# Wider gate and up pieces, and more places for the first expert job of an MoE trunk

## What was changed

- Gate and up pieces after chunk 0 hold one block of 128 input rows by 1024 columns (two chunks), where they held two blocks by 512 columns. The contiguous run in HBM is 4 KB for them, as for down pieces, and was 2 KB. The chunks are now computed in pairs (kinds `gates` and `ups`, eight pieces each), with other PSUM banks and another order of the pieces, in narrow and wide jobs.
- The first job's own places are 16 where they were 13: a new buffer `low_slots` of 12 KB a partition holds its pieces 0 to 2, which are loaded ahead of the branch weights of layer 1's mixer. The 12 KB are taken from the scratch of the dynamic transfers, which goes to 4 KB.
- 13 of the 16 places are used a second time in the first job, by the piece 44 places later, once the first piece was multiplied.
- Filler matmuls (`keep_busy`) ahead of the routing are 8 and 4 where they were 6 and 3.

```diff
+AGAIN = 44
-ONCE = [("ex", 0, (15, 16))] + [("parts", n, (23 + 2 * n, 24 + 2 * n)) for n in range(4)] + [("jT", 0, (37, 38)), ("y", 0, (40,))]
+ONCE_GROUPS = [("low", 0, (0, 1, 2)), ("ex", 0, (18, 19))]
+ONCE_GROUPS += [("parts", n, (26 + 2 * n, 27 + 2 * n)) for n in range(4)] + [("jT", 0, (40, 41)), ("y", 0, (43,))]
+ONCE = [(name, k, r, tuple(n + AGAIN for n in r if n + AGAIN < FFE)) for name, k, r in ONCE_GROUPS]
...
+def expert_chunks(n):
+    kinds = [("gate", 0), ("up", 0)]
+    for p in range(n // 2):
+        kinds += [("gates", p), ("down", 2 * p - 1), ("ups", p)] if p else [("gates", p), ("ups", p)]
+        kinds.append(("down", 2 * p))
     kinds += [("down", n - 2), ("down", n - 1)]
+    order, at = [], 0
+    for kind, c in kinds:
+        pieces = KT if kind in ("gates", "ups") else 4
+        order.append((kind, c, at, pieces))
+        at += pieces
+    return order
...
 def narrow_pieces(n):
+    out = [(kind, 0, q) for q in range(4) for kind in ("gate", "up")]
+    for p in range(n // 2):
+        out += [(kind, p, k) for k in range(KT) for kind in ("gates", "ups")]
+        out += (down_pieces(2 * p - 1) if p else []) + down_pieces(2 * p)
+    return out + down_pieces(n - 2) + down_pieces(n - 1)
...
+        low_slots = sb("low_slots", [P, 3, PIECE])
...
+            def once_free(g, i, u):
+                name, k, places = ONCE[g][:3]
+                if u:
+                    sp.wait_ge(s["n_used"], places[i] + 1)
+                elif name == "low":
+                    return
+                elif name == "ex":
                     sp.wait_ge(s["w_used"], EX0 - 8)
...
+                    elif kind in ("gates", "ups"):
+                        cols = slice(COLS * (2 * c + 1), COLS * (2 * c + 3))
+                        src = (gate if kind == "gates" else up)[:, q:q + 1, cols]
...
+                if layer:
+                    expert(0, 0, range(3))
                 for half in range(2):
                     k_major(w_branch_a[layer], u + half, COLS * half, COLS)
...
                 if layer:
-                    expert(0, 0, range(4))
+                    expert(0, 0, range(3, 7))
...
-            expert(0, 0, range(4, FFE))
+            expert(0, 0, range(7, FFE))
...
-            keep_busy(6)
+            keep_busy(8)
...
             def job(j, w):
...
+                    if kind == "gates" and c:
+                        pe.wait_ge(s["silu_done"], D0 + NCX * w + 2 * c + 1)
+                    if kind == "ups":
+                        pe.wait_ge(s["act_done"], D0 + NCX * w + 2 * c + 1)
+                        if c == 0:
+                            pe.wait_ge(s["aT_lo_done"], T0 + NCX * w + 1)
...
+                        elif kind in ("gates", "ups"):
+                            row_piece(m, q, q == 0, [[w_banks(kind[:-1], 2 * c + 1 + h) for h in range(2)]],
+                                      jT_hi, jT_lo, 1, w)
...
+                def gates_ups(p, k):
+                    sources = raw_piece("gates", p, k), raw_piece("ups", p, k)
+                    for h in range(2):
+                        for n, src in enumerate(sources):
+                            ins = mm((B1, B0)[h][NARROW * n:NARROW * (n + 1), :], x_narrow[:, k, :],
+                                     src[:, COLS * h:COLS * (h + 1)], start=(k == 0), stop=True,
+                                     skip_group_check=True)
...
                 pe.wait_ge(s["n_x_ready"], i + 1)
+                for q in range(4):
+                    gate_up(q)
+                for p in range(NCX // 2):
+                    if p:
+                        pe.wait_ge(s["n_act_done"], NCX * i + 2 * p + 1)
+                    elif behind == "wide":
                         pe.wait_ge(s["spread_ready"], j)
+                    for k in range(KT):
+                        gates_ups(p, k)
+                        if k < 2 and p:
+                            turn_act(2 * p - 1 + k)
+                        elif k == 1:
+                            turn_act(0)
...
+                    for c in (2 * p - 1, 2 * p) if p else (0,):
+                        downs(c)
...
-            keep_busy(3)
+            keep_busy(4)
...
-    nc = bacc.Bacc("TRN2", target_bir_lowering=False, num_devices=1)
+    nc = bacc.Bacc("TRN2", target_bir_lowering=False, num_devices=1, dynamic_dma_scratch_size=4096)
```

More of the change, by code:

```diff
@@ L83, in ffn_order, with down_pieces @@
     return order, at
[L86 to L93, removed]
-    kinds += [("down", n - 2), ("down", n - 1)]
-    return [(kind, c, 4 * i, 4) for i, (kind, c) in enumerate(kinds)]
-def narrow_pieces(n):
[L100 to L106, removed]
+def expert_chunks(n):
[3 more added lines that the diff above has]
+        kinds.append(("down", 2 * p))
+    kinds += [("down", n - 2), ("down", n - 1)]
+    order, at = [], 0
[4 more added lines that the diff above has]
+    return order
+def down_pieces(c):
+    return [("down", c, q) for q in range(4)]
+def narrow_pieces(n):
+    out = [(kind, 0, q) for q in range(4) for kind in ("gate", "up")]
[3 more added lines that the diff above has]
+    return out + down_pieces(n - 2) + down_pieces(n - 1)
 def is_narrow(j):
@@ L330, in program @@
         assert len(RING_SLOTS) == RING and RING_SLOTS[RAW0] == ("raw", 0)
-        once = {r: (g, i) for g, (name, k, places) in enumerate(ONCE) for i, r in enumerate(places)}
+        once = {r: (g, i, u) for g, (name, k, *uses) in enumerate(ONCE) for u, places in enumerate(uses)
+                for i, r in enumerate(places)}
         ring_of_first = {r: n for n, r in enumerate(r for r in range(FFE) if r not in once)}
@@ L348, in once_slot @@
         def once_slot(r):
-            g, i = once[r]
-            name, k, places = ONCE[g]
+            g, i, u = once[r]
+            name, k = ONCE[g][:2]
+            if name == "low":
+                return low_slots[:, i, :]
             if name == "parts":
@@ L393, in wait_first_loaded @@
             if r in once:
-                g = once[r][0]
-                eng.wait_ge(once_loaded[g], 16 * len(ONCE[g][2]))
+                g, i, u = once[r]
+                eng.wait_ge(once_loaded[g], 16 * sum(len(places) for places in ONCE[g][2:3 + u]))
             else:
@@ L404, in program @@
         assert n == FFD
-        expert_order = expert_pairs(len(EXPERT_W))
-        assert 4 * len(expert_order) == FFE and len(EXPERT_W) % 2 == 1
+        expert_order = expert_chunks(len(EXPERT_W))
+        assert sum(n for kind, c, at, n in expert_order) == FFE and len(EXPERT_W) % 2 == 1
         def ends(order):
@@ L419, in turns, with chunk_turns, chunk_ends, w_banks @@
             return at
[L421 to L425, removed]
-            return at
+        def chunk_turns(order):
+            at_of = {(kind, c): start for kind, c, start, n in order}
+            at = {0: at_of["gates", 0] + 1}
+            for p in range(1, (len(at_of) + 1) // 2):
+                if ("gates", p) in at_of:
+                    at[2 * p - 1] = at[2 * p] = at_of["gates", p] + 1
+            last = max(c for kind, c in at_of if kind == "down")
+            at[last - 1] = at_of["down", last - 2] + 1
+            at[last] = at_of["down", last - 1]
+            return at
+        def chunk_ends(order):
+            at = {}
+            for kind, c, start, n in order:
+                if kind in ("gates", "ups"):
+                    at[kind[:-1], 2 * c + 1] = at[kind[:-1], 2 * c + 2] = start + n - 1
+                else:
+                    at[kind, c] = start + n - 1
+            return at
+        def w_banks(kind, c):
+            if c == 0:
+                return B4 if kind == "gate" else B5
+            return ((B0, B1) if kind == "gate" else (B4, B5))[(c + 1) % 2]
+        def turn_bank(c):
+            return (B6, B7)[c % 2] if c else B4
         def load_pair_count(eng):
@@ L431, in load_pair_count, with n_bank @@
             return eng.value_load(pair_count[0:1, 0:1], min_val=PAIRS, max_val=PAIRS + MORE_PAIRS)
+        def n_bank(c):
+            return (B0, B1)[c % 2] if c else B5
         narrow_order = narrow_pieces(len(EXPERT_W))
@@ L558, in expert @@
                         src = down[:, 4 * c + q:4 * c + q + 1, :]
+                    elif kind in ("gates", "ups"):
+                        cols = slice(COLS * (2 * c + 1), COLS * (2 * c + 3))
+                        src = (gate if kind == "gates" else up)[:, q:q + 1, cols]
                     else:
                         src = (gate if kind == "gate" else up)[:, 2 * q:2 * q + 2, COLS * c:COLS * (c + 1)]
-                    dst = expert_slot(r, j == 0).rearrange("p (k n) -> p k n", k=1 if kind == "down" else 2)
+                    dst = expert_slot(r, j == 0).rearrange("p (k n) -> p k n", k=2 if kind in ("gate", "up") else 1)
                     if j == 0 and r in once:
-                        once_free(once[r][0])
+                        once_free(*once[r])
                         sp.dma_start(dst, src).then_inc(once_loaded[once[r][0]], 16)
```

(121 more changed lines are left out.)

18 lines of the change are left out of this document (8 added, 10 removed).

## What the kernel has to compute

```python
def swiglu(h, wg, wu, wd):
    return (jax.nn.silu(h @ wg) * (h @ wu)) @ wd

def moe_swiglu(h, router_w, wg, wu, wd):
    logits = (h @ router_w).astype(jnp.float32)
    top_val, top_idx = lax.top_k(logits, TOP_K)          # 2 of 8
    top_w = jax.nn.softmax(top_val, axis=-1)
    gates = jnp.sum(jax.nn.one_hot(top_idx, N_EXPERTS, dtype=jnp.float32) * top_w[..., None], axis=-2).astype(h.dtype)
    y = jnp.zeros_like(h)
    for e in range(N_EXPERTS):
        y = y + gates[..., e:e + 1] * swiglu(h, wg[e], wu[e], wd[e])
    return y

def reference(...):
    for layer in range(DEPTH):                           # 2
        h = rms_norm(x, mix_norm_g[layer])
        x = x + hybrid_mixer(h, rel_bias, ...)
        h = rms_norm(x, ffn_norm_g[layer])
        if layer % 2 == 0:
            x = x + swiglu(h, dense_w_gate[j], dense_w_up[j], dense_w_down[j])
        else:
            x = x + moe_swiglu(h, router_w[j], expert_w_gate[j], expert_w_up[j], expert_w_down[j])
    return x
```

## Where the time went without the edit

| | |
|---|---|
| time, median of 3 runs | 1426.55 us (1426.37 to 1427.56) |
| the profiled execution, time / span | 1429.34 us / 1427.5 us |
| PE busy | 1398.3 us (98%) |
| DVE / ACT busy | 796.8 us (56%) / 665.0 us (47%) |
| HBM read | 452.69 MB, 318 GB/s over the span |
| q1, the loads' queue | 203376 packets, 452.50 MB |
| chain that ended last | PE 87%, DMA 5%, DVE 3%, ACT 3% |
| DMA in the 40 slices | 9545537555445367999999999999999999999997 |

### One profiled run, no edit

One profiled execution on the slowest core, in us unless ns is written; L12 is line 12 of the kernel. 1 busy time (PEld: TensorE's weight loads), 2 busy tenths in 40 slices (PEclk: granted clock), 3 DMA queues, 4 the chain that ended last, 5 costly groups with the idle time before them and its releaser, 6 DMA issues.

```text
span 1427.5 us, 19337 instructions
## 1 busy us (share of the span) xinstructions
PE 1398.3 (98%) x6875; PEld 956.5 (67%) x6875; DVE 796.8 (56%) x1130; ACT 665.0 (47%) x894; POOL 10.3 (1%) x22
## 2 busy tenths in 40 slices
PE   8999999999999999999999999998999999999997
PEld 8887888888898878634325788434788434788432
DVE  5878675554568786321113998213998313998211
ACT  7647565444466665300003787103787203787200
POOL 2000000000000000000000000000000000000000
PEclk9999999999999999899999999999999999999999
DMA  9545537555445367999999999999999999999997
GB/s 354 198 148 179 175 129 252 181 179 198 139 169 201 120 235 267 349 374 409 411 412 411 410 411 411 411 412 409 410 411 411 411 412 410 409 411 411 409 410 283
DMA packets 204398, 455.05 MB, mean 319 GB/s; under 512 B 12872, under 2 KB 15184, under 8 KB 204304
## 3 DMA queue, kind: packets, MB, share of 16 engines
q1 hardware_dynamic: 203376, 452.50, 83.5%
q0 software_dynamic: 752, 1.23, 0.4%
q10 hardware_dynamic: 176, 0.07, 0.0%
HBM read 452.69 MB, written 1.06 MB: 318 GB/s over the span
## 4 chain that ended last, share of the span: by engine, by line
PE 87%; DMA 5%; DVE 3%; ACT 3%; SPq 1%; issue 1%; DVEq 0%; ACTq 0%
PE pA L673 47%; PE pA L1181 15%; PE pB L673 9%; PE pA L1191 7%; DMA raw<-expert_w_gate_dram 3%; PE pB L697 2%; PE pB L1096 1%; SPq L568 1%; PE pB L1200 1%; DVE w_lo L1660 1%; DMA raw<-expert_w_down_dram 1%; ACT w_hi L1291 1%; PE pA L697 1%; DMA last_slots<-expert_w_up_dram 1%; PE pB L1122 1%
## 5 line engine op out<-in xcount | busy, mean ns | idle before, releaser
L1660 DVE TENSOR_TENSOR w_lo<-raw,w_hi 128x1024 fp32r<-128x1024 f32 x232 | 277.3, 1221 | 78.4 <-ACT w_hi L1291 73.2
L1291 ACT ACTIVATE w_hi<-raw 128x1024 fp32r<-128x1024 f32 x232 | 241.5, 1059 | 98.4 <-PE pA L673 54.0
L1605 ACT ACTIVATE ex_act<-pA 64x512 f32<-64x512 f32 x35 | 20.6, 589 | 340.6 <-PE pA L1181 340.6
L673 PE MATMUL pA<-w_hi,jT_hi 128*128 128x512 f32 x336 | 135.0, 402 | 9.6 <-DVE w_lo L1660 9.6
L673 PE MATMUL pA<-w_hi,jT_lo 128*128 128x512 f32 x336 | 133.1, 396 | 0.0
L673 PE MATMUL pA<-w_lo,jT_hi 128*128 128x512 f32 x336 | 133.0, 396 | 0.0
L2183 DVE TENSOR_TENSOR ex_act<-pA,ex_act 64x512 f32<-64x512 f32 x35 | 24.3, 694 | 169.6 <-ACT ex_act L1605 169.6
L2174 DVE COPY act_narrow<-pB 128x256 f32<-128x256 f32 x35 | 14.8, 424 | 183.3 <-PE pB L1200 183.3
L1181 PE MATMUL pA<-raw,x_narrow 128*64 128x512 f32 x420 | 99.6, 597 | 2.3 <-DMA raw<-expert_w_up_dram 2.2
L1181 PE MATMUL pA<-more,x_narrow 128*64 128x512 f32 x288 | 96.5, 616 | 1.7 <-DVE x_narrow L2167 0.9
L1660 DVE TENSOR_TENSOR early_lo<-raw,early_hi 128x1024 fp32r<-128x1024 f32 x62 | 74.6, 1221 | 34.6 <-ACT early_hi L1291 34.5
(11 more groups left out here) (430 smaller groups left out, 2735.3 us busy)
## 6 DMA issues: line engine op xcount, KB each, us to landing
raw<-expert_w_down_dram SPq DMA_DIRECT2D x111, 512.0 KB, 11.8
raw<-expert_w_up_dram SPq DMA_DIRECT2D x88, 512.0 KB, 12.6
raw<-w_in_dram SPq DMA_DIRECT2D x43, 1024.0 KB, 5.0
raw<-expert_w_gate_dram SPq DMA_DIRECT2D x83, 512.0 KB, 11.7
more<-expert_w_down_dram SPq DMA_DIRECT2D x66, 512.0 KB, 11.1
more<-expert_w_up_dram SPq DMA_DIRECT2D x55, 512.0 KB, 11.3
more<-expert_w_gate_dram SPq DMA_DIRECT2D x47, 512.0 KB, 11.0
last_slots<-expert_w_gate_dram SPq DMA_DIRECT2D x41, 512.0 KB, 10.7
```

Of the source, the lines that this page charges most:

```text
L673: ins = mm(o, r if swap else l, l if swap else r, start=first and n == 0, stop=True, skip_group_check=True)
L1291: f(halves_slot(m)[0], raw_slot(m), ACT.Copy).then_inc(s["w_hi_done"], 1)
L1605: f(ex_act[NARROW:, c % 2], (B0, B1)[c % 2][0:NARROW, :], ACT.Silu).then_inc(s["n_silu_done"], 1)
L1660: tt(lo, raw_slot(m), hi.bitcast(F32), ALU.subtract).then_inc(s["w_lo_done"], 1)
```

## Expected

The prediction took the transfers to bound the kernel from 680 us on. Places (3.8 and 3.5 us) and wider pieces (8 us) summed to 15 us, cut to 13.5 us by TensorE's waits: 1413 us, range 1405 to 1422.

## Measured

The edit saved 1.3% of the run time.

The changed kernel takes 1407.92 us (median; 1406.39 to 1409.7), against 1426.46 us for the kernel before beside it: ratio 0.987, interval 0.9853 to 0.9887, so 18.5 us off. The profiled execution has a span of 1407.9 us.

What follows compares the result with a forecast made beforehand.

Steps and rivals of the forecast that it cites:

- The reading that the transfers set the time: From 680 us on, transfers run at 411 GB/s without a gap and a wait for an expert piece ends the kernel.
- The term of the wider pieces: Expert jobs: 76 of 84 pieces with 4 KB rows give 417 GB/s, worth 11.8 us, counted as 8 us.
- The discount: Wider expert pieces: 11.8 us was cut to 8 us because the burst showing the higher rate is short.
- The term of the places: First job: three more places loaded ahead give 3.8 us, the second use of places 3.5 us.
- the second term: First job: second use of places keeps the lead at 44 pieces, given half of the transfer deficit, 3.5 us.
- The cap by TensorE: After 560 us, TensorE's waits for splits and loads, about 15 us in all, limit the gain; 13.5 us taken.
- The rival, new waits between the double-width chunks: Waits for activations and turns, 2.5 us in each of eight jobs, make TensorE the bound: about 1431 us; slower had chance 0.06.

## Afterwards

### Why the prediction was right, and where its terms were off

**The main cause.** The changed kernel is 18.5 us faster mainly because most gate and up pieces, 48 of the 84 pieces of a job, are now read in runs of 4 KB instead of 2 KB (76 of 84 pieces have 4 KB runs now, 28 had before), and the DMA engines carry those faster. Loading all pieces in 4 KB runs in the otherwise old kernel took 13.3 us off (1425.11 to 1411.77 us) and raised the steady rate from 411 to 419 GB/s; taking the 4 KB runs away from the changed kernel brought 410 GB/s and 1420.45 us. The rest is the second use of the first job's places. The places alone, three more and 13 of the 16 used twice, took 4.8 us off (interval 3.1 to 7.1), and 13.3 and 4.8 make 18.1 of the 18.5 us.

**The reading that the transfers set the time: right.** The loads ran at 411 GB/s from 680 us on, and a transfer stood on the chain of waits at the end. When the rate rose to 419 GB/s, the end moved: 817 us of loads at 411 GB/s take 15.6 us less at 419, and 13.3 us were measured.

**The term of the wider pieces: right cause, too small.** The prediction had taken a rate of 407 GB/s for 2 KB runs and of 417 for the new mix from a stretch of 10 us in which only down pieces (4 KB runs) passed at 419 GB/s, which made 11.8 us, and then had counted only 8 us because the stretch is short. The runs show the full effect: 419 GB/s over 620 us when all pieces have 4 KB runs, 417 to 419 in the changed kernel, and 12.5 to 13.7 us lost when its 4 KB runs are taken away. The discount was the error of this step. It had no row behind it, and a later end of a job in the same profile of the kernel before has the same burst, 408 and then 418 GB/s:

```profile
1178.00:1188.00 10.00, 10.00 (x66) 5.61 (x61) 0.69 (x1) 1.90 (x6) 0.00 (x0) 1.00 1.05 408
1188.00:1198.00 10.00, 10.00 (x50) 3.40 (x49) 1.89 (x5) 1.84 (x6) 0.00 (x0) 1.00 1.03 418
```

The Trainium skill, in "DMA: Bandwidth & Descriptors" under "Why small descriptors are slow (HBM only)", tells of a fixed overhead of some 3 cycles a packet beside one cycle for 32 bytes. An estimate by it, 67 cycles for 2 KB and 131 for 4 KB, is 2.3% in rate. The trace agrees in size: 419 against 407 GB/s, of which the 407 is worked out from the mix, is 2.9%. No run here shows the overhead itself. The Trainium skill, in "DMA: Bandwidth & Descriptors" under "Specifications", gives 512 bytes as the least transfer for line rate; here 2 KB runs still were measurably below 4 KB runs, and the measurement decides.

**The term of the places: too large, and wrongly divided.** The prediction gave 3.8 us to three more pieces loaded ahead and 3.5 us to the second use, 7.3 us together. Measured were 4.8 us for all of it. With three more places that were all used only once, the kernel before took 1424.90 us against 1425.69 us (ratio 0.9995, 0.9986 to 1.0003), nothing that can be told from noise, although 1.5 MB more had arrived before 500 us.

The order of the slots explains it. A piece in a place that is used once frees no slot when TensorE has multiplied it. Counting the pieces from 0, piece 44 is loaded once piece 3 has been multiplied, with 13 places and with 16 places used once: the three pieces that were loaded ahead are three that the loads don't fetch in the first microseconds of the job. The rates fit, though they don't prove it: between 597 and 620 us and between 620 and 640 us the loads ran at 316 and 365 GB/s with the 16 places, and at 324 and 369 with 13, there in a profiled execution whose first job ran 2.8 us later. Counted from the first job's matmuls, about one piece's lead of the three was left at 640 us. With the second use every multiplied piece admits a new one, and the loads of the kernel before ran at 410 GB/s from 620 us on. Taken out of the changed kernel, the second use cost 4.9 us by the times and 6.2 us by the ratios. No run used the old 13 places twice, so what the three new ones add once all are used again is not known. The step that failed is the addition: a lead in pieces and the rate at which slots come free are not two gains, and bytes loaded early count only if the queue doesn't pause for them afterwards.

The deficit of 7.3 us from which the second term was taken was also read from one execution whose granted clock was 0.60 between 590 and 600 us, and 0.88 from 597 to 620 us. In it the 32 gathering matmuls before the first job took 5.94 us; in the changed kernel's profile they took 3.64 us, and in the kernel before with nothing changed but its runs of 4 KB 3.77 us. That profiled execution took 1429.34 us, 2.8 us more than the 1426.55 us of the others beside it, so that a part of its deficit was its own.

The two errors of size went opposite ways, 8 us for 12.5 to 13.7 and 7.3 us for 4.8. That their sum of 15 us came near the 18.5 us owes something to luck.

**The cap by TensorE: too low.** The prediction summed TensorE's waits to about 15 us and cut the forecast to 13.5 us by it. The waits for splits and loads in the same list make 16.9 us. From its first to its last expert matmul TensorE idled 18.1 us in the kernel before (822.8 us less 804.7 us busy) and 5.9 us in the changed one (805.5 less 799.6). So the stretch became 17.3 us shorter, but only 12.2 us of it was idle time that went. The other 5.1 us lie in time counted as busy: the ends of matmuls are modelled, and in the kernel before the narrow gate and up matmuls from the slots `more` had a mean of 616 ns against 596 ns after. A sum of waits was here no upper bound of what the engine could give back. The spans of the two profiled executions lie 19.6 us apart, since the first job also started 2.3 us later in that of the kernel before (597.6 against 595.3 us). That goes with its low granted clock and not with the change: with the runs of 4 KB alone the first job started at 595.6 us.

**The rival, new waits between the double-width chunks: not seen.** The prediction gave 1431 us to a kernel in which TensorE waits for activations, and for their turning by transposes, between the wider pieces. With 2 KB runs the new order, banks, places and fillers together took 1420.45 us, and the old order with the same places 1420.32 us. The largest of TensorE's waits after the change are 4.8 us in total, for splits, and none for activations or turns is over 1 us. The fillers bring nothing that can be seen: 8 and 4 or 6 and 3 make 1407.92 and 1407.82 us.

**What bounds it now.** The loads of the changed kernel are all but done by 1396 us (10 GB/s in the next 4 us), and TensorE's last expert matmul at 1400.8 us; the last transfer on the chain starts at 961.7 us. TensorE sets the end. That a still faster stream of loads has little left to give is likely from this, but no run tried it.

### What to carry to other kernels

When loads run without a gap, the length of the contiguous run is worth a look even well above a kilobyte: 2 KB to 4 KB gave 2.9% in rate here, and the sign of it was in the trace beforehand, in the stretches where only the long runs passed. Count a buffer by the slots that come free while it is consumed, not by the bytes it holds: three more buffers with all 16 used once gave nothing, and with 13 of the 16 used again they gave about 5 us. And when a faster stream meets an engine with few waits, don't take the sum of those waits for the most that can be won: here it was 15 us, and 18.5 us came.

### What was not expected of the hardware

The queue carries 2 KB runs at about 407 GB/s (worked out from 411 for the mix and 419 for 4 KB alone: 1/411 = 1/3 of 1/419 and 2/3 of 1/407) and 4 KB runs at 419 GB/s, a difference of 2.9%. The rates themselves hold over 620 us: 419 with 4 KB runs alone, 410 to 411 with the mix. The share of time in which the DMA engines were busy went down at the higher rate, from 1.04 to 1.03. The granted clock of TensorE between 590 and 600 us, after its pauses for the routing, was 0.60 in the profile of the kernel before, 0.83 in four of the others and 1.00 in three, without regard to the number of fillers; with 2.4 GHz as 1 and 1.2 GHz as the lower level, that is a different share of the same 10 us spent at the lower one.
